# First modulation vectors of a two-layer encoder trunk: conditions as the stationary operand, or weight blocks as the stationary operand

## The chip, the cores and the metric

The kernel runs on one core of a Trainium2 chip. The metric is device time in microseconds (us); it is given as the median of several runs. A profile of one execution gives the start and length of every instruction.

## What is computed

The trunk has two layers, run for a prompt of 512 tokens and a sample of 32 tokens that share all weights. Each layer scales and shifts its normalised input by vectors that come from a per-sequence condition `c`:

```python
mod = (jax.nn.silu(c) @ w_ada + b_ada).reshape(B, N_MOD, 1, D)      # D = 1024, N_MOD = 9
h = rmsnorm(x, norm_g[0]) * (1 + mod[:, 1]) + mod[:, 0]
x = x + 0.5 * mod[:, 2] * swiglu(h, w_up1, w_down1)
```

After that come a mixing block (pooling, retention, gates) and a second feed-forward block, with `mod[:, 3]` to `mod[:, 8]`. Only `mod[:, 0]` and `mod[:, 1]` of layer 0, that is the first 2048 of 9216 columns of `w_ada[0]`, are touched by the change. They are the only modulation vectors that must be there before the first big matrix product can begin.

## The kernel before

Tokens are held as columns: `x[:, kk, t]` has 128 features on the partitions, `KD` = 8 groups `kk` of features, and 544 tokens in two halves of 272 columns. Every large product splits both operands into a rounded high part and a low part, and runs three matmuls for one (hi*hi, hi*lo, lo*hi). Weights come as blocks of 1 MB in two slots `raw[0]`, `raw[1]`. ACT (ScalarE) makes `w_hi`, DVE (VectorE) makes `w_lo`, both in a routine `split`, and TensorE uses them. There is one program for each engine, in a fixed order, tied together by semaphores.

Start of the program, in the order of TensorE's program:

1. The two conditions (16 rows of 128) are transposed into `ps_mod`; ACT takes the silu, DVE copies it to `c_by`, a 128x2 operand for each of the 8 feature groups.
2. `direct_rows(0)`: one chunk of 512 columns of `w_ada`. The weights arrive in 16 pieces of 512 KB (4 chunks, 4 pieces `kp` each, two feature groups `e` in a piece) in a ring of 5 buffers (`FIRST_RING`), loaded by the SP queue. SP may load piece n only when TensorE has counted `ada_used` up to n - 4, so that the buffer is free.
3. 40 transposes (L594, L596) bring `x_in` into the feature layout, paced by DVE's copies out of PSUM (L1342, L1343); four more transposes (L600, L603) bring the bias and norm vectors.
4. `direct_rows(1)` and `direct_rows(2)`.
5. `column_sum` for all `kk` (L579, 32 matmuls of 272 columns): the sums of squares for the RMS norm. ACT then takes the root (L879), DVE the reciprocal (L1242) and the low parts of the first two weight blocks (L1166, L1296, L1298).
6. `direct_rows(3)` and `turn_rows`, and then the first feed-forward block, whose first unit (L509) follows `h` feature group by feature group.

`direct_rows` keeps the 128x2 condition operand stationary and moves 512 weight columns past it, so its result is two rows of 512 numbers. ACT copies these to `mod_row` (`copy_row`, L851), and `turn_rows` transposes 16 pieces of 128 of them into columns of `ps_mod` (L568). DVE then adds the bias and forms the coefficients (`shift_scale`: L1209, L1218, L1220), and `make_h` starts with them (L1249).

The later modulation sets go another way, which the change leaves as it is: DVE multiplies and adds weight rows by the condition (L1188), and TensorE sums over the partitions with `ada_acc` as the stationary operand and one moving column (`mods`, L545). 8 calls in a row make 16 pairs of a weight load and a matmul in the trace, since a float32 product that is no transpose goes through TensorE in two passes.

Of the kernel before, what the change touches and what calls it, by code (L numbers as in the profile page):

```python
# [7 lines left out]
ALU = mybir.AluOpType  # L8
ACT = mybir.ActivationFunctionType
# [3 lines left out]
P = 128  # L13
# [4 lines left out]
KD = D // P  # L18
# [37 lines left out]
RING = 3  # L56
DIRECT = 16
FIRST_RING = 5

# [42 lines left out]
def trunk_kernel(nc, x_prompt, x_sample, c_prompt, c_sample, cache_pool, state_ret, w_ada, b_ada,  # L104
# [4 lines left out]
    with ctx:  # L109
        def sb(name, shape, dt=F32, stack=ctx):  # L110
            return stack.enter_context(nc.sbuf_tensor(name, [P, *shape], dt))

        def sem(name):
            return ctx.enter_context(nc.semaphore(name))
# [11 lines left out]
        c_silu = sb("c_silu", [2 * KD])  # L126
        c_by = sb("c_by", [KD, 2])
        mod_s = sb("mod_s", [24, 2])
        coef = sb("coef", [SETS, 3, KD, 2])
        s_old = sb("s_old", [HEADS, DK])  # L130
        s_new = [sb(f"s_new{p}", [2, DK]) for p in range(2)]
# [6 lines left out]
        with ExitStack() as st:  # L138
            rows_in = sb("rows_in", [DEPTH, 2, P], stack=st)
            x_in = sb("x_in", [TOK, D], stack=st)  # L140
            y_out = sb("y_out", [2, D], stack=st)
            mod_row = sb("mod_row", [4, 512], stack=st)
            c_rows = sb("c_rows", [P], stack=st)
            more_raw = [sb(f"more_raw{n}", [2, 512], stack=st) for n in range(FIRST_RING - RING)]
        with ExitStack() as st:
# [3 lines left out]
        with ExitStack() as st:  # L149
            q = sb("q", [HEADS, T], stack=st)  # L150
            with ExitStack() as st2:
                k = sb("k", [HEADS, T], stack=st2)
# [16 lines left out]
        ps_mod = ctx.enter_context(nc.psum_tensor("ps_mod", [P, 512], F32))  # L169
        ps_misc = ctx.enter_context(nc.psum_tensor("ps_misc", [P, 512], F32))  # L170
        ps_sum = ctx.enter_context(nc.psum_tensor("ps_sum", [P, 2, 512], F32))

        ident = const[:, K_ID:K_ID + P]
# [15 lines left out]
        ada_used = sem("ada_used")  # L189
# [5 lines left out]
        rows_t = sem("rows_t")  # L195
        rows_copied = sem("rows_copied")
        c_ok = sem("c_ok")
        row_copied = sem("row_copied")
        rows_turned = sem("rows_turned")
        acted_ok = sem("acted_ok")  # L200
        u_ready = sem("u_ready")
        x_squared = sem("x_squared")
# [46 lines left out]
        def mod_cols(s, j=0, n=24):  # L249

            return ps_mod[:, 48 * s + 2 * j:48 * s + 2 * (j + n)].rearrange("p (j g) -> p j g", g=2)

        first_raw = ada_raw + more_raw

        def first_bank(c):

            return (ps_misc[:, :], ps_sum[:, 0, :], ps_misc[:, :], ps_mod[:, :])[c]

        def ada_source(layer, c, kp):

# [198 lines left out]
        def _(pe):  # L459
# [4 lines left out]
            mm = pe.matmul  # L464
# [82 lines left out]
                                  start=True, stop=True)  # L547
                last.then_inc(mods_summed, 1)

            def direct_rows(c):  # L550

                if c == 0:
                    pe.wait_ge(c_ready, 1)
                if c == 2:
                    pe.wait_ge(row_copied, 1)
                for kp in range(4):
                    n = 4 * c + kp
                    pe.wait_ge(ada_first[n % FIRST_RING], 16 * (n // FIRST_RING + 1))
                    for e in range(2):
                        last = mm(first_bank(c)[0:2, :], c_by[:, 2 * kp + e, :], first_raw[n % FIRST_RING][:, e, :],  # L560
                                  start=(kp == 0 and e == 0), stop=(kp == 3 and e == 1))
                    last.then_inc(ada_used, 1)

            def turn_rows():

                pe.wait_ge(row_copied, DIRECT // 4)
                for j in range(DIRECT):
                    last = pe.matmul(mod_cols(0, j, 1)[:, 0, :], mod_row[0:2, j // 4, (j % 4) * P:(j % 4 + 1) * P],  # L568
                                     ident[0:2, 0:2], is_transpose=True, start=True, stop=True)
                last.then_inc(rows_turned, 1)  # L570
                ada.step(DIRECT)

            def column_sum(kk, *hfs):

# [2 lines left out]
                for hf in hfs:  # L577
# [3 lines left out]
                    if kk == KD - 1:  # L581
# [3 lines left out]
            pe.wait_ge(c_landed, 16 * 2)  # L585
            pe.matmul(ps_mod[:, 0:2 * KD], c_rows[0:2 * KD, :], ident[0:2 * KD, 0:2 * KD], is_transpose=True,
                      start=True, stop=True).then_inc(c_turned, 1)
            direct_rows(0)
            pe.wait_ge(x_landed, 16 * 2)
            for kk in range(KD):  # L590
                p = kk % 2
                take(p)
                for b in range(JB):
                    pe.matmul(acc[:, 2 * p, b * P:(b + 1) * P], x_in[:, b, kk * P:(kk + 1) * P], ident,  # L594
                              is_transpose=True, start=True, stop=True)
                done(p, pe.matmul(acc[:, 2 * p + 1, 0:TS], x_in[0:TS, JB, kk * P:(kk + 1) * P], ident[0:TS, 0:TS],  # L596
                                  is_transpose=True, start=True, stop=True))
            pe.wait_ge(rows_landed, 16 * 6 * DEPTH)
            for layer in range(DEPTH):
                pe.matmul(ps_sum[:, 1, layer * 192:layer * 192 + R_ALL], rows_in[0:R_ALL, layer, 0, :],  # L600
                          ident[0:R_ALL, 0:R_ALL], is_transpose=True, start=True, stop=True)
                n = R_CACHE
                last = pe.matmul(ps_sum[:, 1, layer * 192 + R_ALL:layer * 192 + R_ALL + n], rows_in[0:n, layer, 1, :],  # L603
                                 ident[0:n, 0:n], is_transpose=True, start=True, stop=True)
            last.then_inc(rows_t, 1)
            direct_rows(1)
            direct_rows(2)

            def ffn(todo):
                for half in range(2):  # L610
# [186 lines left out]

            pe.wait_ge(ones_ok, 1)
            pe.wait_ge(rows_copied, 2 * DEPTH)
            pe.wait_ge(row_copied, 2)  # L800
            for kk in range(KD):
                column_sum(kk, 0, 1)
            for layer in range(DEPTH):
                if layer == 0:
                    direct_rows(3)
                    turn_rows()
                ffn(moved(layer, 0))
                layers_begun[0] = 1
                middle()
                ffn(moved(layer, 2))  # L810
# [3 lines left out]
            for t in range(TOK):  # L814
# [3 lines left out]
                p, rows = t % 2, (P if t < JB else TS)  # L818
# [4 lines left out]
                for kk in range(KD):  # L823
                    last = pe.matmul(acc[0:rows, 2 * p + kk // 4, (kk % 4) * P:(kk % 4 + 1) * P],
                                     x[:, kk, t * P:t * P + rows], ident, is_transpose=True, start=True, stop=True)
# [4 lines left out]
        def _(act):  # L830
# [14 lines left out]
            load_vectors(act, 1, rows_landed)  # L845

            layer_of = [0]

            def copy_row(c):
                act.wait_ge(ada_used, 4 * (c + 1))  # L850
                act.activation(mod_row[0:2, c, :], first_bank(c)[0:2, :], ACT.Copy).then_inc(row_copied, 1)  # L851

            def rest_of_const():
                act.dma_start(const[:, K_COS:K_ALL], consts[:, K_COS:K_ALL]).then_inc(const_in, 16)
# [48 lines left out]
            def turn(s, first=False):  # L903

                if not first:
                    last_square(0)
                norm_root(0)
                if first:
                    norm_root(1)
                    split(0)  # L910
                    split(1)
                    copy_row(3)
                    rest_of_const()
                for q in (0, 1):
                    round_h(s, q)
                if not first:
                    last_square(1)
                for q in (2, 3, 4, 5, 6, 7):
                    round_h(s, q)
                    if q == 5 and s != 1 and not first:  # L920
                        split(1)
                if not first:
                    norm_root(1)

            act.wait_ge(c_turned, 1)
            act.activation(c_silu[:, :], ps_mod[:, 0:2 * KD], ACT.Silu).then_inc(c_ok, 1)
            copy_row(0)
            for kk in range(KD):
                pairs[kk % 2].step()

# [2 lines left out]
            for layer in range(DEPTH):  # L933
# [2 lines left out]
                    .then_inc(rows_copied, 1)  # L936
                act.activation(cache_t[:, layer * R_CACHE:(layer + 1) * R_CACHE],
                               ps_sum[:, 1, o + R_ALL:o + R_ALL + R_CACHE], ACT.Copy).then_inc(rows_copied, 1)
            copy_row(1)
            copy_row(2)  # L940

            def down_steps(n, p, last_half):

# [189 lines left out]
        def _(dve):  # L1133
# [5 lines left out]
            def step(ins):  # L1139
                ins.then_inc(dve_step, 1)  # L1140
                steps.step()

            def settled():

                dve.wait_ge(dve_step, steps.at())
# [57 lines left out]

            sets_due = []

            def bias_of(s, layer, j, n):

                for g in range(2):
                    step(dve.tensor_tensor(mod_s[:, j:j + n, g], mod_cols(s, j, n)[:, :, g],  # L1209
                                           vec_t[:, layer * R_ALL + R_B + 24 * s + j:layer * R_ALL + R_B + 24 * s + j + n],  # L1210
                                           ALU.add))
                settled()

            def shift_scale(s, layer):

                bias_of(s, layer, 0, 2 * KD)
                o = layer * R_ALL + R_N + KD * s
                step(dve.tensor_copy(coef[:, s, 0, :, :], mod_s[:, 0:KD, :]))  # L1218
                for g in range(2):
                    step(dve.scalar_tensor_tensor(coef[:, s, 1, :, g], mod_s[:, KD:2 * KD, g], 1.0,  # L1220
                                                  vec_t[:, o:o + KD], ALU.add, ALU.mult))
                settled()
# [79 lines left out]
            def turn(s, before=None):  # L1302

                def second_half(q):
                    if before is not None and q == 0:
                        half_x(1, before)
                if before is not None:
                    half_x(0, before)
                reciprocal_root(0)
                if before is None:  # L1310
                    reciprocal_root(1)
                    split(0)
                    split_second()
                    dve.wait_ge(rows_turned, 1)
                    shift_scale(0, 0)
                make_h(s, 0, second_half)
                if s != 1 and before is not None:
                    split_second()
                if before is not None:
                    reciprocal_root(1)  # L1320
# [17 lines left out]
            for kk in range(KD):  # L1338
                p = kk % 2
# [279 lines left out]
```

## Time and profile before

| | |
|---|---|
| runs | 2570.5, 2573.15, 2575.48 us; median 2573.15 us |
| profiled execution | 2573.15 us, of which the span from first to last instruction is 2571.3 us |
| TensorE busy | 2470.5 us, 96% of the span |
| VectorE, ScalarE, GpSimd busy | 58%, 30%, 10% |
| mean granted TensorE clock | 0.988 of full speed |
| first large product begins | 56.66 us after the start of the span |

The engines are named PE (TensorE's matmuls), PEld (its weight loads, which overlap the matmuls), DVE, ACT, POOL and SP. A busy PE is one whose records cover the time; it is not a PE at its peak. The granted clock is 1.00 at 2.4 GHz and 0.50 at 1.2 GHz; before the first change of level is recorded the profile shows 1.00 whatever the level was.

### The profile page before, as it was taken

Reading aid. Unit: us, or ns where it says so; the run is one execution under the profiler, and the core shown is the slowest. Engines: PE = TensorE matmul, PEld = TensorE weight load, DVE = VectorE, ACT = ScalarE, POOL = GpSimd, SP = SyncE. Lnnn points to the kernel's source line nnn. Section 1 sums busy time; section 2 is a strip of 40 time slices with the busy share of each in tenths; the row PEclk is TensorE's granted clock in tenths of the full one; section 3 lists DMA queues with packets and bytes.
Section 4 is the critical chain, followed back from the end, with each engine's and each line's share of the span. In section 5 each row is a group of like instructions: output and inputs, shape, how many; then the busy total and the mean of one; then the engine's idle time right before and its main releaser. Section 6 shows DMA issues by size and latency. Waiting matters only on the chain. (4 is left out here: it accounts for less than half of the span.)

```text
span 2571.3 us, 42877 instructions
## 1 busy us (share of the span) xinstructions
PE 2470.5 (96%) x19085; PEld 2398.9 (93%) x19085; DVE 1488.7 (58%) x2322; ACT 762.2 (30%) x988; POOL 246.0 (10%) x262
## 2 busy tenths in 40 slices
PE   7999999899899999999999999998889998999998
PEld 3999999888799899999989999998879998999998
DVE  3776775545744677663367777746456556343334
ACT  4322222423422432222342222234233335222223
POOL 2110111200000211000121001011000003000001
PEclk9999999999999999999999999999999999999998
DMA  8455552321223255542245455432112223323322
GB/s 263 146 149 151 171 159 85 92 58 42 65 71 97 85 157 151 151 139 78 79 123 163 134 164 164 132 104 73 41 46 76 83 83 97 85 68 105 92 64 69
DMA packets 401158, 279.92 MB, mean 109 GB/s; under 512 B 10090, under 2 KB 379218, under 8 KB 400846
## 3 DMA queue, kind: packets, MB, share of 16 engines
q1 hardware_dynamic: 379027, 204.73, 27.9%
q0 software_dynamic: 18432, 67.12, 8.5%
q10 hardware_dynamic: 3515, 5.34, 0.6%
q8 instruction: 150, 2.46, 0.4%
q14 instruction: 34, 0.28, 0.0%
HBM read 273.74 MB, written 3.40 MB: 108 GB/s over the span
## 5 line engine op out<-in xcount | busy, mean ns | idle before, releaser
L484 PE MATMUL acc<-h_hi,w_hi 128*128 128x272 f32 x3648 | 1056.0, 289 | 8.0 <-DVE q L1483 3.6
L484 PE MATMUL acc<-h_lo,w_hi 128*128 128x272 f32 x3648 | 1052.8, 289 | 0.0
L484 PE MATMUL acc<-h_hi,w_lo 128*128 128x272 f32 x3648 | 1052.7, 289 | 0.0
L1166 DVE TENSOR_TENSOR w_lo<-raw,w_hi 128x2048 fp32r<-128x2048 f32 x218 | 499.2, 2290 | 351.3 <-ACT w_hi L860 351.2
L484 PEld LDWEIGHTS acc<-h_hi,w_hi 128*128 128x128 f32 x3648 | 689.5, 189 | 10.6 <-issue 9.7
L484 PEld LDWEIGHTS acc<-h_lo,w_hi 128*128 128x128 f32 x3648 | 689.4, 189 | 0.0
L484 PEld LDWEIGHTS acc<-h_hi,w_lo 128*128 128x128 f32 x3648 | 687.8, 189 | 0.0
L860 ACT ACTIVATE w_hi<-raw 128x2048 fp32r<-128x2048 f32 x224 | 427.7, 1910 | 320.2 <-PE acc L484 210.5
L484 PE MATMUL acc<-u_lo,w_hi 128*128 128x272 f32 x1408 | 404.6, 287 | 0.0
L484 PE MATMUL acc<-u_hi,w_lo 128*128 128x272 f32 x1408 | 404.6, 287 | 0.0
L484 PE MATMUL acc<-u_hi,w_hi 128*128 128x272 f32 x1408 | 403.7, 287 | 0.0
L951 ACT ACTIVATE acted<-acc 128x272 f32<-128x272 f32 x176 | 69.9, 397 | 822.9 <-PE acc L484 814.6
L1188 DVE SCALAR_TENSOR_TENSOR ada_acc<-ada_raw,c_by,ada_acc 128x512 f32<-128x512 f32 x448 | 307.6, 746 | 0.3
L1350 DVE TENSOR_TENSOR prod<-acted,acc 128x272 f32<-128x272 f32 x176 | 76.9, 437 | 371.6 <-ACT acted L951 364.9
L484 PEld LDWEIGHTS acc<-u_hi,w_hi 128*128 128x128 f32 x1408 | 265.2, 188 | 0.3
L484 PEld LDWEIGHTS acc<-u_hi,w_lo 128*128 128x128 f32 x1408 | 264.9, 188 | 0.0
L484 PEld LDWEIGHTS acc<-u_lo,w_hi 128*128 128x128 f32 x1408 | 264.6, 188 | 0.0
L402 POOL TENSOR_TENSOR h_lo<-prod,h_hi 128x544 fp32r<-128x544 f32 (+1 forms) x62 | 83.7, 1354 | 1225.9 <-ACT h_hi L873 1225.7
L1327 DVE SCALAR_TENSOR_TENSOR x<-acc,coef,x 128x272 f32<-128x272 f32 (+2 forms) x270 | 93.1, 400 | 136.9 <-PE acc L484 126.6
L444 POOL DMA_DIRECT2D ada_raw<-in_w_ada x128 | 92.6, 724 | 761.7 <-DVE ada_acc L1188 745.9
L872 ACT ACTIVATE prod<-x 128x544 f32<-128x544 f32 (+1 forms) x62 | 38.0, 613 | 189.2 <-issue 174.3
L509 PE MATMUL acc<-h_hi,w_hi 128*128 128x272 f32 x192 | 63.0, 328 | 29.6 <-DVE h_lo L1271 19.9
(189 smaller groups left out, 2549.0 us busy)
## 6 DMA issues: line engine op xcount, KB each, us to landing
raw<-in_w_up SPq DMA_DIRECT2D x176, 512.0 KB, 5.3
ada_raw<-in_w_ada POOLq DMA_DIRECT2D x128, 512.0 KB, 4.2
raw<-in_w_in SPq DMA_DIRECT2D x72, 512.0 KB, 4.7
raw<-in_w_down SPq DMA_DIRECT2D x64, 384.0 KB, 4.2
raw<-in_w_down SPq DMA_DIRECT2D x64, 320.0 KB, 3.4
raw<-in_w_o SPq DMA_DIRECT2D x32, 256.0 KB, 2.9
ada_raw<-in_w_ada SPq DMA_DIRECT2D x10, 512.0 KB, 6.1
raw<-in_w_pool_out SPq DMA_DIRECT2D x16, 256.0 KB, 3.0
```

Source lines behind the costliest of these rows:

```text
L402: pool.tensor_tensor(h_lo[:, n, a:b], square_of(n)[:, a:b], h_hi[:, n, a:b].bitcast(F32), ALU.subtract)\
L444: pool.dma_start(ada_raw[slot][:, :, :], ada_source(l, c, kp)).then_inc(ada_landed[slot], 16)
L484: last = mm(out, ws(a, kk), xs(b, kk), start=(kk == 0 and n == 0), stop=(kk == nk - 1 and n == 2))
L509: last = mm(acc[:, 2 * bank + b, 0:HT], w[c][:, b, kk, :], (h_hi, h_lo)[d][:, kk, cols(hf)], start=(kk == 0 and n == 0), stop=(kk == KD - ...
L860: act.activation(w_hi[p][:, :], raw[p][:, :], ACT.Copy).then_inc(w_rounded, 1)
L872: act.activation(square_of(n)[:, a:b], x[:, n, a:b], ACT.Square)
L951: act.activation(acted[:, p, 0, :], acc[:, 2 * p, 0:HT], ACT.Silu).then_inc(acted_ok, 1)
L1166: dve.tensor_tensor(w_lo[p][:, :], raw[p][:, :], f(w_hi[p][:, :]), ALU.subtract).then_inc(w_split, 1)
L1188: last = dve.scalar_tensor_tensor(to[:, g, :], ada_raw[slot][:, e, :], by, to[:, g, :], ALU.mult, ALU.add)
L1327: last = dve.scalar_tensor_tensor(x[:, n, c:c + b - a], acc[:, 2 * p + hf, a:b], coef[:, s, 2, n, g:g + 1], x[:, n, c:c + b - a], ALU.mult ...
L1350: dve.tensor_tensor(prod[:, p, 0, :], acted[:, p, 0, :], acc[:, 2 * p + 1, 0:HT], ALU.mult).then_inc(acc_free[p], 1)
```

## The change

The weight blocks of the first four chunks become the stationary operand, 128x128 at a time, and the two conditions move past them as 2 columns. The result comes out as columns, so the two rows, ACT's four copies and the 16 transposes go. Each piece `kp` has its own 2 columns of `ps_mod` for each block, and DVE adds the four partial sums (`tensor_reduce`) before the bias.

```diff
+        def first_part(j, kp):
+            c = FIRST_PARTS + (4 * j + kp) * 2
+            return ps_mod[:, c:c + 2]
+        def first_parts():
+            return ps_mod[:, FIRST_PARTS:FIRST_PARTS + 8 * DIRECT].rearrange("p (j k g) -> p j g k", k=4, g=2)
...
-            def direct_rows(c):
+            def direct_columns(c):
                 if c == 0:
                     pe.wait_ge(c_ready, 1)
-                if c == 2:
-                    pe.wait_ge(row_copied, 1)
                 for kp in range(4):
                     n = 4 * c + kp
                     pe.wait_ge(ada_first[n % FIRST_RING], 16 * (n // FIRST_RING + 1))
-                    for e in range(2):
-                        last = mm(first_bank(c)[0:2, :], c_by[:, 2 * kp + e, :], first_raw[n % FIRST_RING][:, e, :],
-                                  start=(kp == 0 and e == 0), stop=(kp == 3 and e == 1))
+                    for b in range(4):
+                        for e in range(2):
+                            last = mm(first_part(4 * c + b, kp), first_raw[n % FIRST_RING][:, e, b * P:(b + 1) * P],
+                                      c_by[:, 2 * kp + e, :], start=(e == 0), stop=(e == 1))
                     last.then_inc(ada_used, 1)
-
-            def turn_rows():
-                pe.wait_ge(row_copied, DIRECT // 4)
-                for j in range(DIRECT):
-                    last = pe.matmul(mod_cols(0, j, 1)[:, 0, :], mod_row[0:2, j // 4, (j % 4) * P:(j % 4 + 1) * P],
-                                     ident[0:2, 0:2], is_transpose=True, start=True, stop=True)
-                last.then_inc(rows_turned, 1)
-                ada.step(DIRECT)
...
-            pe.wait_ge(row_copied, 2)
...
                 if layer == 0:
-                    direct_rows(3)
-                    turn_rows()
+                    direct_columns(3)
+                    ada.step(DIRECT)
...
-            def copy_row(c):
-                act.wait_ge(ada_used, 4 * (c + 1))
-                act.activation(mod_row[0:2, c, :], first_bank(c)[0:2, :], ACT.Copy).then_inc(row_copied, 1)
...
-                    dve.wait_ge(rows_turned, 1)
-                    shift_scale(0, 0)
+                    dve.wait_ge(ada_used, DIRECT)
+                    step(dve.tensor_reduce(mod_first[:, :, :], first_parts(), mybir.AxisListType.X, ALU.add))
+                    settled()
+                    shift_scale(0, 0, mod_first)
```

`FIRST_PARTS` is 256, `mod_first` a new tile of 16x2 numbers for each partition; `direct_rows(0)`, `(1)`, `(2)` become `direct_columns(0)`, `(1)`, `(2)` at their old places, and the calls of `copy_row` are gone.

## Rows read from the trace of the kernel before

**Rows 1.** The page: busy time, share of the span and count of one engine

```profile
PE 2470.5 (96%) x19085; PEld 2398.9 (93%) x19085; DVE 1488.7 (58%) x2322; ACT 762.2 (30%) x988; POOL 246.0 (10%) x262
```

**Rows 2.** Waits from 0 to 75 us: total, times, longest

```profile
DVE rstd L1242 <- ACT rstd L879: 19.8, 1, 19.8
ACT L879 <- PE ps_sum L579: 3.4, 1, 3.4
```

**Rows 3.** Timeline of TensorE's matmuls, start: start us, us, instruction, idle before

```profile
7.17 3.57 PE L560 MATMUL ps_misc<-ada_raw,c_by 128*2 128x512 f32 x4 [3.30 <-DVE c_by L1336]
11.15 2.18 PE L560 MATMUL ps_misc<-ada_raw,c_by 128*2 128x512 f32 x4 [0.41 <-DMA ada_raw<-in_w_ada]
14.66 1.88 PE L560 MATMUL ps_misc<-ada_raw,c_by 128*2 128x512 f32 x4 [1.32 <-DMA ada_raw<-in_w_ada]
16.38 1.88 PE L560 MATMUL ps_misc<-more_raw,c_by 128*2 128x512 f32 x4
18.19 0.66 PE L594 MATMUL acc<-const,x_in 128*128 128x128 f32 x4
...
39.64 0.39 PE L579 MATMUL ps_sum<-h_hi,ones 128*128 128x272 f32 x1
...
43.87 1.88 PE L560 MATMUL ps_mod<-ada_raw,c_by 128*2 128x512 f32 x4
...
46.93 3.60 PE L560 MATMUL ps_mod<-more_raw,c_by 128*2 128x512 f32 x8 [1.19 <-DMA more_raw<-in_w_ada]
```

**Rows 4.** Timeline of DVE, ACT and PE, 45 to 56 us

```profile
45.59 3.74 DVE L1242 RECIPROCAL rstd<-rstd 128x272 f32<-128x272 f32 x2 [19.76 <-ACT rstd L879]
...
52.28 0.59 ACT L851 ACTIVATE mod_row<-ps_mod 2x512 f32<-2x512 f32 x1 [2.75 <-PE ps_mod L560]
...
52.71 1.22 DVE L1298 TENSOR_TENSOR w_lo<-raw,w_hi 128x1024 fp32r<-128x1024 f32 x1
...
52.92 1.16 PE L568 MATMUL ps_mod<-const,mod_row 2*128 2x2 f32 x16 [0.68 <-ACT mod_row L851]
54.12 0.26 DVE L1209 TENSOR_TENSOR mod_s<-ps_mod,vec_t 128x16 f32<-128x16 f32 x2 [0.20 <-PE ps_mod L568]
...
54.77 1.33 DVE L1249 SCALAR_TENSOR_TENSOR tmp<-x,coef,rstd 128x272 f32<-128x272 f32 x3
```

**Rows 5.** Stretches: PE, PEld, DVE, ACT, POOL busy (count), PEclk, DMA share, GB/s

```profile
25.80:39.60 13.80, 13.80 (x33) 2.64 (x32) 0.02 (x1) 5.52 (x13) 6.09 (x5) 1.00 0.72 222
...
56.60:59.50 2.90, 2.84 (x12) 2.88 (x13) 2.90 (x5) 2.08 (x6) 1.74 (x2) 0.50 0.95 378
59.70:64.00 4.30, 4.30 (x37) 4.30 (x36) 4.08 (x11) 3.13 (x10) 1.83 (x2) 1.00 1.19 292
```

**Rows 6.** Timeline of TensorE's weight loads around one `mods` call

```profile
124.13 1.87 PEld L545 LDWEIGHTS ps_mod<-const,ada_acc 128*128 128x128 f32 x16
125.92 0.19 PEld L484 LDWEIGHTS acc<-h_hi,w_hi 128*128 128x128 f32 x1
```

**Rows 7.** Timeline at the low clock: weight loads, and four last transposes

```profile
1852.36 0.33 PEld L484 LDWEIGHTS acc<-w_hi,h_lo 128*128 128x128 f32 x1
1852.57 0.33 PEld L484 LDWEIGHTS acc<-w_hi,h_hi 128*128 128x128 f32 x1
...
2562.13 1.11 PE L824 MATMUL acc<-const,x 128*128 128x128 f32 x4 [1.51 <-DVE x L1564]
```

**Rows 8.** Stretches around a fall, one without, and low ones (columns as Rows 5)

```profile
1803.80:1807.20 3.40, 1.67 (x6) 0.57 (x4) 2.44 (x7) 2.24 (x7) 0.00 (x0) 1.00 0.00 0
1848.20:1851.60 3.40, 2.67 (x19) 2.20 (x18) 0.83 (x4) 0.69 (x2) 0.00 (x0) 1.00 0.01 2
1851.60:1855.00 3.40, 3.40 (x17) 3.40 (x18) 0.81 (x1) 1.91 (x1) 0.00 (x0) 0.50 0.14 39
...
506.70:510.10 3.40, 3.40 (x17) 3.40 (x17) 1.68 (x1) 1.69 (x1) 1.11 (x1) 0.50 0.00 0
```

**Rows 9.** Groups by line and shape, 0 to 60 us: busy us, mean ns

```profile
L1342 DVE COPY x<-acc 128x512 f32<-128x512 f32 x8 | 5.5, 690 | 12.6 <-PE acc L596 12.6
```

More of the change, by code:

```diff
@@ L58 @@
 FIRST_RING = 5
+FIRST_PARTS = 256
 MID = (("pool", 0), ("w", 0), ("qk", 0), ("w", 1), ("win", 0), ("win", 1), ("v", 0), ("w", 0), ("qk", 1),
@@ L128, in trunk_kernel @@
         mod_s = sb("mod_s", [24, 2])
+        mod_first = sb("mod_first", [DIRECT, 2])
         coef = sb("coef", [SETS, 3, KD, 2])
@@ L141, in trunk_kernel @@
             y_out = sb("y_out", [2, D], stack=st)
-            mod_row = sb("mod_row", [4, 512], stack=st)
             c_rows = sb("c_rows", [P], stack=st)
@@ L197, in trunk_kernel @@
         c_ok = sem("c_ok")
-        row_copied = sem("row_copied")
-        rows_turned = sem("rows_turned")
         acted_ok = sem("acted_ok")
@@ L253, in trunk_kernel @@
         first_raw = ada_raw + more_raw
-        def first_bank(c):
-            return (ps_misc[:, :], ps_sum[:, 0, :], ps_misc[:, :], ps_mod[:, :])[c]
+        def first_part(j, kp):
[3 more added lines that the diff above has]
+            return ps_mod[:, FIRST_PARTS:FIRST_PARTS + 8 * DIRECT].rearrange("p (j k g) -> p j g k", k=4, g=2)
         def ada_source(layer, c, kp):
@@ L587, in _ @@
                       start=True, stop=True).then_inc(c_turned, 1)
-            direct_rows(0)
+            direct_columns(0)
             pe.wait_ge(x_landed, 16 * 2)
@@ L605, in _ @@
             last.then_inc(rows_t, 1)
-            direct_rows(1)
-            direct_rows(2)
+            direct_columns(1)
+            direct_columns(2)
             def ffn(todo):
@@ L911, in turn @@
                     split(1)
-                    copy_row(3)
                     rest_of_const()
@@ L926, in _ @@
             act.activation(c_silu[:, :], ps_mod[:, 0:2 * KD], ACT.Silu).then_inc(c_ok, 1)
-            copy_row(0)
             for kk in range(KD):
@@ L938, in _ @@
                                ps_sum[:, 1, o + R_ALL:o + R_ALL + R_CACHE], ACT.Copy).then_inc(rows_copied, 1)
-            copy_row(1)
-            copy_row(2)
             def down_steps(n, p, last_half):
@@ L1204, in _, with bias_of @@
             sets_due = []
-            def bias_of(s, layer, j, n):
+            def bias_of(s, layer, j, n, rows=None):
+                rows = mod_cols(s, j, n) if rows is None else rows
                 for g in range(2):
-                    step(dve.tensor_tensor(mod_s[:, j:j + n, g], mod_cols(s, j, n)[:, :, g],
+                    step(dve.tensor_tensor(mod_s[:, j:j + n, g], rows[:, :, g],
                                            vec_t[:, layer * R_ALL + R_B + 24 * s + j:layer * R_ALL + R_B + 24 * s + j + n],
@@ L1212, in bias_of, with shift_scale @@
                 settled()
-            def shift_scale(s, layer):
-                bias_of(s, layer, 0, 2 * KD)
+            def shift_scale(s, layer, rows=None):
+                bias_of(s, layer, 0, 2 * KD, rows)
                 o = layer * R_ALL + R_N + KD * s
```

## The prediction

> **What bounds the kernel now.** I read the page first. PE is busy 96% of the span [rows 1], and after the start one product follows the other, so time that the start loses or gains moves everything behind it and is not made up. The change touches only the start, so the question is when the first unit (L509) can begin. It begins at 56.66 us.
>
> The waits of the first 75 us say who is late there. DVE's longest wait is for the root, and ACT before it waits for the column sums on PE [rows 2]. So two chains meet at `shift_scale`, and both hang on PE:
>
> - the norm chain: PE does chunk 0, the x transposes, chunks 1 and 2, then the column sums; then come the root and DVE's reciprocals and splits, which end at 52.71 + 1.22 = 53.93 us [rows 3, 4];
> - the modulation chain: PE does chunk 3 to about 52.24 us, then ACT's copy (52.28), then 16 transposes (52.92, 1.16 us); DVE can add the bias at 54.12 us [rows 4].
>
> The second ends only 0.19 us later than the first. Taking the copy and the transposes (1.8 us) off the modulation chain alone can therefore gain 0.2 us at most: DVE isn't free before. What counts is what the change does to PE's rate, since chunks 0 to 2 lie ahead of the column sums in PE's order.
>
> **A piece `kp`, old and new.** Old: two products, each in two passes of 512 columns, 4 matmuls. The 8 pieces of chunks 1 and 2 fill 25.8 to 39.6 us without idle time, 13.8 / 8 = 1.72 us each [rows 5]. New: 4 blocks x 2 groups = 8 products, 16 pairs of a 128x128 weight load and a matmul of 2 columns. The trace has this form: `mods` runs 16 pairs with one moving column in 125.92 - 124.13 = 1.79 us, 0.112 us a pair [rows 6]. Two columns for one add next to nothing. So at the high clock the new piece costs 1.79 us against 1.72: all the streaming that is saved is paid again as weight loads. This gives no gain, and 0.07 us of loss for each piece.
>
> **The clock.** The `mods` row is at the high clock, with 272-column products right before and behind. In the start the narrow matmuls stand alone, piece after piece. What the clock then does is the choice on which this prediction rests. Two stretches speak to it. From 1803.8 to 1807.2 PE is busy 1.67 us and loads weights for 0.57 us; the clock stays high. From 1848.2 to 1851.6 PE is busy 2.67 of 3.4 us and loads weights for 2.20 us; here the clock falls, and the next stretch is low [rows 8]. So neither a high busy share nor busy weight loads held the clock. What ran before the fall was short matmuls, each behind a weight load, at the tail of a retention head; in the other stretch a few long ones. The new code is the extreme of the first kind: a weight load for every 2 columns. I take it that the clock is low during it.
>
> The Trainium skill, "TensorE: Matmul & The Clock Gate", section "Why this matters for your kernels", asks only to keep TensorE continuously busy and without idle gaps to get and hold the full clock. Read so, the new stream would hold it; the fall at 1851.6 us happened at a busy share of 78%, which speaks against that reading. It is the first rival below.
>
> At the low clock weight loads start 1852.57 - 1852.36 = 0.21 us apart [rows 7], and the four final transposes, 128x128 stationary and 128 moving, take 1.11 us against 0.66 us for four at the high clock [rows 3, 7]. Neither row is a narrow pair at the low clock, and none exists; from below the pair costs the 0.112 us of rows 6, from above 2 x 0.112 = 0.224. I take 0.215, nearest to the spacing of the loads, so 3.45 us for a piece.
>
> **The sum, step by step.**
>
> 1. Chunk 0 (+3.4 us). The first piece takes 3.57 us now already, since PE starts low [rows 3], and the new one the same. Then: piece 1 from its landing, 11.15, to 14.6; piece 2 (landed 14.66) to 18.1; piece 3 to 21.6. The x transposes start at 18.19 now, so 3.4 later.
> 2. The transposes, 18.2 to 25.8 us now, run at the high clock. At the low one four cost 1.11 - 0.66 = 0.45 us more, so 8 groups and the vector transposes some +4. PE works densely here, and the clock may rise midway: +1.7. I take +2.8.
> 3. Chunks 1 and 2: 8 pieces at 3.45 = 27.6 instead of 13.8 us, +13.8; if the clock had risen, one or two pieces still run at 1.8 before it falls, +10.5. I take +12.
> 4. Column sums, 32 matmuls in 4.1 us now. Low, matmuls of this width are 0.23 us apart (12 in 2.84 us) and high 0.12 (37 in 4.30) [rows 5]. Low stretches under dense work last 2.9 us in rows 5 and 3.4 in rows 8, and from 506.7 to 510.1 PE is fully busy and still low [rows 8]. So all low +3.2, a rise after some 3 us +1.4; I take +2.0.
>
> The norm chain is thus 3.4 + 2.8 + 12 + 2.0 = 20.2 us later, and DVE is free at 53.93 + 20.2 = 74.1 us.
>
> 5. Chunk 3 starts at 43.87 + 20.2 = 64.1. Now it takes until 52.24, with 1.19 us of waiting for a load [rows 3]. That load no longer waits: SP asks for piece n when piece n - 5 is used, and the pieces between now take twice as long. Two pieces high, two low: 3.6 + 6.9 = 10.5 us, so 74.6 us (71.3 all high, 77.9 all low). Against DVE's 74.1 the later one is 74.6.
> 6. The `tensor_reduce` takes 128 numbers a partition to 32. Nothing in the trace is like it; below is L1209's 16 elements out of PSUM (0.13 us each of two), above the 512-element copy at 0.69 us [rows 4, 9]. In proportion to the elements, 0.28; with the wait for its own result 0.35. So the bias starts at 75.0 us instead of 54.12: +20.9. ACT's four copies are off the path and gain nothing: PE waits for them only before the turn.
> 7. The first unit. Now PE starts it low and rises at 59.6 us, 2.9 us in [rows 5]. It may stay low for longer, 3 to 6 us; each low product costs 0.1 us more, less what it would have waited for `h`. I take +0.6 (0 to +1.2).
>
> Sum: +21.5 us. The profiled execution took 2573.15 us, the same as the median, so the forecast is 2594.6 us. All lower ends together (3.4 + 1.7 + 10.5 + 1.4 + 0.3) give +17, all upper ones (3.6 + 4 + 13.8 + 3.2, chunk 3 all low +3, reduce +0.7, unit +1.2) +29; if the clock falls, 2590 to 2602 us. Nothing hides any of it: the loads come earlier relative to PE, and later stages are PE's.
>
> **Rivals.**
>
> - *The clock holds* (not slower). For it: PE is without idle time in the new stream, and every `mods` call kept the clock. Against it: the fall at 1851.6 [rows 8]. Then steps 1 to 4 are eleven times 0.07 us, step 5 is hidden behind DVE, and step 6 costs 0.35 less the 0.19 of waiting that goes: +0.8 to +1, 2574 us, no change that can be told. It decides from the granted clock between the transposes and the column sums: 1.00 there, and this is the case.
> - *The clock falls, but narrow pairs keep 0.112 us* because weight loads don't slow down. Then a piece stays at 1.8 us at either level; left are the low transposes (+2.8), the low column sums (+2), 0.8 for the pieces, and 0.6 for the unit: +6, 2579 us. Against it: weight loads last 0.33 us at the low clock and 0.19 at the high one [rows 6, 7]. The same page of the Trainium skill, section "LDWEIGHTS (loading the stationary operand)", gives a load's time by its columns alone, 107 ns for 128 as an estimate, with no second figure for the low clock; by that this case would come true.
> - *Narrow pairs are cheaper than `mods` shows.* The 16 turns have 2 columns and take 1.16 us, 0.07 each [rows 4]. At that price a piece costs 1.1 us, and chunks 1 and 2 would save 0.6 x 8 = 5 us, as far as the loads keep up: 2568 us. Against it: the turns are transposes of 2 rows in one pass; the `mods` row has the exact form.
>
> **Chances.** The clock falls and the pair doubles 0.85; falls with cheap loads 0.04; holds 0.08; cheaper pairs 0.03. The time is that of the first. The range: 2590 to 2602 for the first case, but its low side is where a partly held clock or cheap pairs would lead, so I go down to 2585 us; up to 2602. It leaves out the other three and some of the first. About 0.2% (5 us) is what the measurement can tell. Slower 0.87, within 0.2% 0.10, faster 0.03.
>
> **What the profile after would show.** Right: the granted clock 0.50 through most of `direct_columns(1)` and `(2)`, weight loads some 0.21 us apart, column sums from about 58 us, first unit from about 77 us, DVE's wait for the root near 38 us, and no difference behind that. Step 3 is wrong if the clock is 1.00 there; step 5 is wrong if DVE stands long between its last split and the reduce, or if a piece of chunk 3 waits for its load. The prediction fails as a whole if a later stage was bound by something that the late start lets catch up.

## The result, and the profile after

| | before | changed |
|---|---|---|
| median | 2572.66 us (5 runs, 2570.50 to 2575.48) | 2597.17 us (5 runs, 2588.74 to 2598.74) |
| span of the profiled execution | 2571.3 us | 2595.3 us |
| ratio | | 1.0084, 95% interval 1.0073 to 1.0095 |

The changed kernel is slower by 24.5 us; forecast were 21.5 us, and 2594.6 us (2585 to 2602). That difference of the medians makes a ratio of 1.0095, the upper end of the interval: three of the five runs of the changed kernel lie between 2597 and 2599 us, the other two at 2592.83 and 2588.74. The two profiled executions differ by 24.0 us in their spans.

The timeline of TensorE's matmuls of the changed kernel, which answers to [rows 3]; L563 is the new product, L588 and L590 are the x transposes, L573 the column sums, L513 the first unit. A pair is one weight load and its matmul, so a piece has 16 of them:

```profile
7.10 3.57 PE L563 MATMUL ps_mod<-c_by,ada_raw 128*128 128x2 f32 x16 [3.35 <-DVE c_by L1324]
11.42 7.07 PE L563 MATMUL ps_mod<-c_by,ada_raw 128*128 128x2 f32 x32 [0.75 <-DMA ada_raw<-in_w_ada]
18.35 3.55 PE L563 MATMUL ps_mod<-c_by,more_raw 128*128 128x2 f32 x16
21.76 1.09 PE L588 MATMUL acc<-const,x_in 128*128 128x128 f32 x4
...
30.75 1.11 PE L588 MATMUL acc<-const,x_in 128*128 128x128 f32 x4
...
33.37 3.57 PE L563 MATMUL ps_mod<-c_by,more_raw 128*128 128x2 f32 x16
36.80 10.38 PE L563 MATMUL ps_mod<-c_by,ada_raw 128*128 128x2 f32 x48
47.04 6.97 PE L563 MATMUL ps_mod<-c_by,more_raw 128*128 128x2 f32 x32
53.87 6.96 PE L563 MATMUL ps_mod<-c_by,ada_raw 128*128 128x2 f32 x32
60.69 0.57 PE L573 MATMUL ps_sum<-h_hi,ones 128*128 128x272 f32 x1
...
66.55 1.84 PE L563 MATMUL ps_mod<-c_by,ada_raw 128*128 128x2 f32 x16
68.25 4.07 PE L563 MATMUL ps_mod<-c_by,more_raw 128*128 128x2 f32 x32
72.19 3.55 PE L563 MATMUL ps_mod<-c_by,ada_raw 128*128 128x2 f32 x16
79.47 0.56 PE L513 MATMUL acc<-h_hi,w_hi 128*128 128x272 f32 x1 [3.73 <-DVE h_lo L1257]
```

One piece of 16 pairs has two prices here. In chunks 0, 1 and 2 it takes 3.4 us: the 48 pairs from 36.80 to 47.04 are 0.213 us apart. The first piece of chunk 3 takes 68.25 - 66.55 = 1.70 us, 0.106 us a pair. The last takes 3.55 again. The transposes take 11.6 us, to 33.37, where they took 7.6 before. The clock did not fall on the way: by these spacings it was low from the first piece on, and rose only in the column sums.

DVE's timeline of the changed kernel, to be read beside [rows 4]:

```profile
68.36 3.74 DVE L1228 RECIPROCAL rstd<-rstd 128x272 f32<-128x272 f32 x2 [35.43 <-ACT rstd L868]
...
75.48 1.22 DVE L1284 TENSOR_TENSOR w_lo<-raw,w_hi 128x1024 fp32r<-128x1024 f32 x1
76.61 0.28 DVE L1301 TENSOR_REDUCE mod_first<-ps_mod 128x32 f32<-128x128 f32 x1
76.93 0.26 DVE L1195 TENSOR_TENSOR mod_s<-mod_first,vec_t 128x16 f32<-128x16 f32 x2
```

L1301 is the new reduce, and L1195 adds the bias, the first step of `shift_scale`. The reduce follows the last split without idle time, since chunk 3 had ended at 72.19 + 3.55 = 75.74 us. So the norm chain sets the start, and it is late because the column sums on PE are.

Two stretches of the changed kernel within chunk 3, with the columns of [rows 5]. The code is the same in both, and the granted clock is recorded:

```profile
66.60:71.30 4.70, 4.70 (x45) 4.70 (x44) 2.91 (x2) 4.69 (x5) 0.00 (x0) 1.00 0.50 157
71.50:75.70 4.20, 4.20 (x21) 4.15 (x20) 4.17 (x4) 0.80 (x1) 0.00 (x0) 0.50 0.56 226
```

45 pairs in 4.70 us at the full clock, 21 in 4.20 at half of it (a pair cut by an edge counts as one). So some 45 of the 64 pairs of chunk 3 ran high, nearly three of its four pieces. The first recorded level of this run begins at 64.6 us; before it the profile prints 1.00 for all stretches, and the level is read from the spacing. Behind the first unit nothing differs: the first product behind it (L484 before, L488 after) begins at 64.08 us before and at 88.10 us after, 24.0 us apart, like the spans. The two rows, of before and of after:

```profile
64.08 0.29 PE L484 MATMUL acc<-h_hi,w_hi 128*128 128x272 f32 x1
```

```profile
88.10 0.29 PE L488 MATMUL acc<-h_hi,w_hi 128*128 128x272 f32 x1
```

### The profile page after: what moved, and what is told of

Same layout as the page of the kernel before. It is cut to its first block and busy times, and to the rows that moved or that the text cites. A ratio compares the mean times of both kernels' runs of the same rounds, so it can differ in the third digit from the quotient of the medians.

```text
span 2595.3 us, 43224 instructions
## 1 busy us (share of the span) xinstructions
PE 2496.2 (96%) x19261; PEld 2447.5 (94%) x19261; DVE 1489.9 (57%) x2323; ACT 759.9 (29%) x984; POOL 246.2 (9%) x262
## 5 line engine op out<-in xcount | busy, mean ns | idle before, releaser
L488 PE MATMUL acc<-h_hi,w_hi 128*128 128x272 f32 x3648 | 1055.1, 289 | 8.5 <-ACT rstd L1040 3.8
L488 PE MATMUL acc<-h_hi,w_lo 128*128 128x272 f32 x3648 | 1053.1, 289 | 0.0
L488 PE MATMUL acc<-h_lo,w_hi 128*128 128x272 f32 x3648 | 1051.6, 288 | 0.0
L488 PEld LDWEIGHTS acc<-h_hi,w_hi 128*128 128x128 f32 x3648 | 688.6, 189 | 11.0 <-issue 10.2
L488 PEld LDWEIGHTS acc<-h_lo,w_hi 128*128 128x128 f32 x3648 | 688.8, 189 | 0.0
L488 PEld LDWEIGHTS acc<-h_hi,w_lo 128*128 128x128 f32 x3648 | 687.1, 188 | 0.0
L488 PE MATMUL acc<-u_hi,w_hi 128*128 128x272 f32 x1408 | 405.1, 288 | 0.0
L488 PE MATMUL acc<-u_hi,w_lo 128*128 128x272 f32 x1408 | 405.0, 288 | 0.0
L488 PE MATMUL acc<-u_lo,w_hi 128*128 128x272 f32 x1408 | 403.9, 287 | 0.0
L488 PEld LDWEIGHTS acc<-u_hi,w_hi 128*128 128x128 f32 x1408 | 265.1, 188 | 0.3
L488 PEld LDWEIGHTS acc<-u_lo,w_hi 128*128 128x128 f32 x1408 | 265.1, 188 | 0.0
L488 PEld LDWEIGHTS acc<-u_hi,w_lo 128*128 128x128 f32 x1408 | 264.8, 188 | 0.0
L513 PE MATMUL acc<-h_hi,w_hi 128*128 128x272 f32 x192 | 63.6, 331 | 30.9 <-DVE h_lo L1257 21.3
```

The lines of the kernel that those rows point to most:

```text
L488: last = mm(out, ws(a, kk), xs(b, kk), start=(kk == 0 and n == 0), stop=(kk == nk - 1 and n == 2))
L513: last = mm(acc[:, 2 * bank + b, 0:HT], w[c][:, b, kk, :], (h_hi, h_lo)[d][:, kk, cols(hf)], start=(kk == 0 and n == 0), stop=(kk == KD - ...
```

## Experiments

Theory A: the narrow matmuls let the clock fall, and with it the price of every pair doubles. Theory B: a row of lone weight loads costs 0.213 us a pair by itself, and the clock is a side effect. Theory C: the time goes into other waits.

**The same weight loads with 128 moving columns** (`wide128`). The conditions are columns 0 and 1 of a tile whose other 126 columns hold a constant. The products of those fall into columns of `ps_mod` that a later product overwrites or that nobody reads, so the regions lie in the order in which they are computed, and DVE sums chunk by chunk:

```diff
-            c = FIRST_PARTS + (4 * j + kp) * 2
-            return ps_mod[:, c:c + 2]
+            c = FIRST_PARTS + (16 * (j // 4) + 4 * kp + j % 4) * 2
+            return ps_mod[:, c:c + WIDE]
...
-                                      c_by[:, 2 * kp + e, :], start=(e == 0), stop=(e == 1))
+                                      c_wide[:, 2 * kp + e, :], start=(e == 0), stop=(e == 1))
...
+                    for c in range(4):
+                        step(dve.tensor_reduce(mod_first[:, 4 * c:4 * c + 4, :], first_parts(c), mybir.AxisListType.X,
+                                               ALU.add))
```

> As the changed kernel, with the same weight loads and the same number of matmuls, but each moves 128 columns past the weights instead of 2: the two conditions and 126 columns of a constant, whose products fall into columns that a later product overwrites or that nobody reads; DVE sums the chunks in four small reductions. Theory A (narrow matmuls let the clock fall, and a pair of load and matmul doubles from 0.107 to 0.213 us): with wide ones the clock stays high after the start, a pair costs 0.107 to 0.112 us, chunks 1 and 2 take 14.2 us instead of 27.3, the transposes 7.6 instead of 11.6; time 2574 to 2576 us, within 0.2% of the kernel before. Theory B (a row of lone weight loads costs 0.213 us a pair by itself, or the loads of the buffers do it, and the clock is a side effect): pairs stay at 0.213 us, time 2595 us or more. Theory C (the loss lies in another order of waits, not in the pairs): 2590 us or more, with high clock.

Measured: 2574.18 us (10 runs) against 2575.16 us for the kernel before on the same chip, ratio 1.000 (0.9991 to 1.0010). From its timeline of matmuls, the first two pieces of chunk 0, then chunks 1 and 2:

```profile
7.15 3.78 PE L565 MATMUL ps_mod<-c_wide,ada_raw 128*128 128x128 f32 x16 [3.33 <-DVE c_wide L1330]
11.31 2.05 PE L565 MATMUL ps_mod<-c_wide,ada_raw 128*128 128x128 f32 x16 [0.39 <-DMA ada_raw<-in_w_ada]
...
26.18 2.05 PE L565 MATMUL ps_mod<-c_wide,more_raw 128*128 128x128 f32 x16
28.07 5.52 PE L565 MATMUL ps_mod<-c_wide,ada_raw 128*128 128x128 f32 x48
33.42 3.74 PE L565 MATMUL ps_mod<-c_wide,more_raw 128*128 128x128 f32 x32
37.00 3.74 PE L565 MATMUL ps_mod<-c_wide,ada_raw 128*128 128x128 f32 x32
```

Chunks 1 and 2 as one stretch, with the columns of [rows 5]:

```profile
26.20:40.60 14.40, 14.40 (x130) 14.40 (x130) 0.00 (x0) 4.90 (x12) 6.06 (x5) 1.00 0.70 213
```

The 48 pairs are now (33.42 - 28.07) / 48 = 0.111 us apart. With 64 times the columns a pair takes half the time. This kernel too begins at the low clock (3.78 us for the first piece), but its recorded level is 1.00 from 10.9 us on, until PE waits for the first unit. The whole loss is gone, with every weight load and transfer of the changed kernel still there, in the same order: B and C fall.

**32 and 64 moving columns** (`wide32`, `wide64`; `WIDE` is 32 or 64, nothing else changes).

> The same with 32 moving columns instead of 128 (still more than ten times the 2 columns of the changed kernel, weight loads unchanged). Theory A, if 32 columns a load are still too little work for the array: pairs at 0.213 us in chunks 1 and 2, time 2590 to 2599 us. If any widening helps (the width matters little and something else in the wide kernel does it): 2574 to 2576 us.

> As the kernel with 128 moving columns, with 64 of them: same loads, same count of matmuls. The pair at the high clock is set by its weight load (0.107 us) in either. Theory A says only that the time is one of two: about 2575 us if 64 columns a load hold the clock, 2590 to 2599 us if they don't, and that the spacing of the weight loads in chunks 1 and 2 (0.107 or 0.213 us) goes with it. A time between the two, with evenly spaced loads, would be against it.

Measured, one run each: 2597.99 us and 2594.78 us, like the changed kernel. The 48 pairs in chunks 1 and 2 of the one with 64:

```profile
36.83 10.45 PE L565 MATMUL ps_mod<-c_wide,ada_raw 128*128 128x64 f32 x48
47.07 7.04 PE L565 MATMUL ps_mod<-c_wide,more_raw 128*128 128x64 f32 x32
```

10.24 / 48 = 0.213 us a pair, evenly. There are two prices here and none between: of the four widths tried only 128 came out of the low clock in chunk 0. That is not the same as keeping a high clock. Chunk 3 follows the column sums, during which the clock rose in the changed kernel and in both of these, and there 64 columns kept it:

```profile
66.83 1.89 PE L565 MATMUL ps_mod<-c_wide,ada_raw 128*128 128x64 f32 x16
68.56 3.74 PE L565 MATMUL ps_mod<-c_wide,more_raw 128*128 128x64 f32 x32
72.13 1.95 PE L565 MATMUL ps_mod<-c_wide,ada_raw 128*128 128x64 f32 x16
```

The pieces cost 1.7 to 1.8 us, 0.11 us a pair, and the row of the last has 1.95 us, where it has 3.55 with 2 columns and 3.60 with 32. So the same stream of 64 columns ran at either level, at the one at which it began. This is one execution, and 7.2 us of it.

**Chunk 0 alone in the new form** (`chunk0_narrow`; chunks 1 to 3 keep rows, copies and turns; chunk 3's rows use another PSUM bank).

```diff
-            direct_rows(0)
+            direct_columns(0)
...
-                for j in range(DIRECT):
+                for j in range(4, DIRECT):
```

> The kernel before, with chunk 0 alone in the new form; chunks 1 to 3 move rows, and are copied and turned as before. Theory A: chunk 0 ends 3.5 us later, the transposes run at the low clock (+4 us), and the wide rows of chunk 1 begin low and bring the clock back within about two pieces (+2 to +4 us, a piece 3.4 instead of 1.72); column sums and chunk 3 as before; in all +9 to +12 us, 2582 to 2585 us. Theory B (pairs cost 0.213 us whatever the clock, nothing carries over): +3.5 us, 2576 us. Rival that chunk 0 is hidden behind the landing of its weights: no change.

Measured: 2583.76 us against 2575.16, ratio 1.0034 (1.0021 to 1.0047), +8.6 us: inside the expected times, just under the expected difference, and with an interval of +5.4 to +12.1 us that leaves out B's +3.5. Its timeline of matmuls after chunk 0, and one row of chunk 3:

```profile
22.02 1.09 PE L616 MATMUL acc<-const,x_in 128*128 128x128 f32 x4
...
33.62 3.38 PE L582 MATMUL ps_sum<-more_raw,c_by 128*2 128x512 f32 x4
36.84 5.31 PE L582 MATMUL ps_sum<-ada_raw,c_by 128*2 128x512 f32 x12
...
57.19 5.26 PE L582 MATMUL ps_misc<-more_raw,c_by 128*2 128x512 f32 x8 [2.15 <-DMA more_raw<-in_w_ada]
```

The part that isn't the change's own is the larger one. Chunk 0 ends 3.8 us later, at 22.02 instead of 18.19. The transposes, untouched, last 11.6 us instead of 7.6, and the first piece of rows takes 3.2 us instead of 1.72. From the second piece on (three in 5.3 us) the old price is back. That answers B: the low clock is carried into other work. Up to the column sums these parts make 9.3 us. Chunk 3 was expected as before and was not: PE waits 2.15 us for a load there instead of 1.19, and its two middle pieces take 5.26 us instead of 3.60, partly at the low clock. This execution, at 2587.20 us, is the slowest of six, so how much of that is in the median isn't shown.

**Chunk 0 wide, chunks 1 to 3 narrow** (`wide_chunk0`), the complement, made from the 128-column kernel:

```diff
+                width = 2 if c else WIDE
...
-                                      c_wide[:, 2 * kp + e, :], start=(e == 0), stop=(e == 1))
+                                      c_wide[:, 2 * kp + e, 0:width], start=(e == 0), stop=(e == 1))
```

> The 128-column kernel, with 128 moving columns in chunk 0 alone and 2 in chunks 1 to 3: the part of the changed kernel that the run with chunk 0 alone narrow leaves out. Theory A: chunk 0 and the transposes as in the kernel before; chunks 1 and 2 begin at the high clock, one or two pieces run at 1.7 us, the rest at 3.4, so +10 to +13.5 us; column sums +1.5 to +2; chunk 3 ends near the splits or up to 2 us behind them; in all +12 to +16 us, 2587 to 2590 us. With the +8.6 us of chunk 0 alone that adds up to about the +24 us of the whole change. If the clock holds once it is high and pieces follow without idle time, no change: 2575 us. If the effects overlap (whoever goes low first pays for all), the whole +24 us less the 7 us of chunk 0 and the transposes is 17 us or more.

Measured: 2586.04 us against 2572.20, ratio 1.0053 (1.0036 to 1.0070), +13.8 us, 1 us below what was expected for the median and inside the range for the difference. Here the clock is recorded from 10.2 us on. Matmuls, and then stretches:

```profile
26.12 2.57 PE L566 MATMUL ps_mod<-c_wide,more_raw 128*128 128x2 f32 x16
28.55 10.38 PE L566 MATMUL ps_mod<-c_wide,ada_raw 128*128 128x2 f32 x48
```

```profile
25.90:29.00 3.10, 3.10 (x21) 3.01 (x20) 0.23 (x2) 2.79 (x6) 3.02 (x3) 0.72 0.00 0
29.00:35.00 6.00, 6.00 (x30) 6.00 (x30) 0.00 (x0) 2.35 (x8) 3.27 (x3) 0.50 0.56 168
35.00:53.00 18.00, 18.00 (x85) 18.00 (x86) 0.00 (x0) 0.00 (x0) 0.00 (x0) 0.50 0.90 260
```

This is the direct picture of the mechanism. PE comes out of the transposes at the full clock, begins the narrow pairs without idle time, and is at half clock before the first piece is over: a mean of 0.72 over the first stretch puts the fall at 29.0 - (1 - 0.72) x 3.1 / 0.5 = 27.3 us. It is low for all 24 us of the next two stretches, at a busy share of 100%. The two halves give 8.6 + 13.8 = 22.4 us of the whole change's 24.5; the intervals of the three, of 3 to 4 us either way, allow equality.

**Chunk 3 alone in the new form** (`chunk3_narrow`; the 12 turns of the other chunks move ahead of it, ACT's last copy and 4 turns go).

```diff
-                    direct_rows(3)
                     turn_rows()
+                    direct_columns(3)
```

> The kernel before, with chunk 3 alone in the new form; the 12 turns of the other chunks move ahead of it, and ACT's last copy and 4 turns go from the end. Theory A: chunk 3 begins at the high clock and ends between 52.2 and 56 us, as the clock holds for two or three of its four pieces; 0 to +2.5 us, which the timing can hardly tell from no change. If the end of the modulation chain was what the change should have gained on: -1.8 us. Theory B: four pieces at 3.4 us, end at 57.6 us or later, +4 us or more.

Measured: 2575.66 us against 2575.16, ratio 1.0007 (0.9998 to 1.0016). The profiled execution, with a span of 2574.9 us, was one of low clock for most of the chunk:

```profile
45.00:48.90 3.90, 2.42 (x22) 2.31 (x22) 2.96 (x2) 3.89 (x5) 0.00 (x0) 1.00 1.04 383
49.10:58.40 9.30, 9.27 (x44) 9.18 (x44) 5.11 (x4) 0.75 (x1) 0.00 (x0) 0.50 0.94 331
```

Chunk 3 ended at 58.4 us, later than the 52.2 to 56 us expected, and the bias began at 58.79 instead of 54.12. That end alone would fit B, which put it at 57.6 us or later. But B has one price, and here are two: 22 pairs in 2.42 busy us at the full clock and 44 in 9.27 at half. The median over ten runs is 0.5 us above before (-0.5 to +4.1), with B's +4 at the upper edge. That fewer pieces run low in other executions would explain why the median shows so little of the 4.7 us; it isn't shown, since one was profiled. The tail that the change removes, a copy and turns, gives no gain here either; 1.8 us were to come if it set the start.

**A version meant to gain**: the 128-column form with chunk 2 behind the column sums, and the old form with the same move; the first two weight blocks of the feed-forward are asked for two pieces earlier in both.

```diff
-                        if n == 12:
+                        if n == 10:
...
-            direct_columns(2)
...
+                    direct_columns(2)
                     direct_columns(3)
```

> The 128-column kernel with chunk 2 moved behind the column sums (and the first two weight blocks of the feed-forward asked for two pieces of w_ada earlier). The norm chain then has 7 us to spare, and the modulation chain sets the start of the first unit, without ACT's last copy and the turns. Theory A with chains as read: column sums from about 33.5 us, chunk 3 ends at 51 to 52.5 us, bias at 51.5 to 53 us instead of 54.1; 2570 to 2573 us, a gain of 1 to 2.5 us, at the edge of what can be measured. If the loads of w_ada are what ends chunk 3, no gain: 2574 us or more.

> The kernel before, with the same move of chunk 2 and of the two loads; copies and turns stay. The modulation chain ends with copy and turn, 1.8 us behind chunk 3: bias at 53.3 us or later instead of 54.1, a gain of 0 to 1 us, no change that can be told. The difference to the 128-column kernel with the same move is what the new form's tail is worth once it is on the path: about 1.5 us.

Measured against 2574.40 us: 2575.68 us, ratio 1.0011 (1.0002 to 1.0020), and 2574.59 us, ratio 1.0000 (0.9991 to 1.0009). No gain; the first is even slower by 0.1%. Its expected gain of 1 to 2.5 us was wrong; the case named beside it, that loads of `w_ada` end chunk 3, is the one that came. The second came as expected, but the new form's tail, which was to be worth about 1.5 us here, shows no gain: by the medians the new form is 1.1 us slower than the old one with the same move. In the 128-column version DVE is free at 48.0 us, as meant, but chunk 3 isn't done:

```profile
47.55 1.95 PE L565 MATMUL ps_mod<-c_wide,more_raw 128*128 128x128 f32 x16
51.96 2.66 PE L565 MATMUL ps_mod<-c_wide,more_raw 128*128 128x128 f32 x16 [2.45 <-DMA more_raw<-in_w_ada]
54.41 3.01 PE L565 MATMUL ps_mod<-c_wide,ada_raw 128*128 128x128 f32 x16
```

PE waits 2.45 us for a piece of `w_ada`. SP had begun four loads of the next feed-forward blocks at 45.77 us, because the splits that free their slots now end earlier. That these took the bandwidth from the awaited piece is not shown, and they can't be the whole reason: in the old form with the same move SP begins them at 45.89 us, and no matmul of its chunk 3 waits. Behind the wait the last pieces run partly low (2.66 and 3.01 us). The bias begins at 57.98 us in this execution, of 2579.27 us; five of the eleven runs are that slow (2577.90 to 2580.54), the other six lie at 2573.57 to 2575.68.

## Why the prediction was right, step by step

The decision was right in direction and cause, though what was called a fall was a clock that never rose before the column sums. The steps, each as the difference of the two profiled executions:

1. *Chunk 0, +3.4.* Measured 21.76 - 18.19 = +3.6 [rows 3].
2. *The transposes, +2.8, between a rise midway (+1.7) and all low (+4).* Measured (33.37 - 25.82) - 3.57 = +4.0: all low, the upper end. The clock did not rise in 11.6 us of transposes.
3. *Chunks 1 and 2, +12, between +10.5 and +13.8.* Measured (60.69 - 39.64) - 7.55 = +13.5. Since the clock had not risen in step 2, no piece ran high.
4. *Column sums, +2.0.* DVE's reciprocal begins 68.36 - 45.59 = 22.8 us later [rows 4]; less the 21.05 up to their start, +1.7.
5. *Chunk 3 ends 0.5 us behind the splits.* It ended 1 us before them, 75.74 against 76.70, and the term is 0. Both chains were late by the same 22.7 to 22.8 us instead of 20.2; the difference is chunk 3 itself, 75.74 - 66.55 = 9.2 us instead of 10.5, since nearly three pieces ran high and not two.
6. *The reduce, 0.28 and 0.35 with its wait.* 0.28 us, and 0.32 to the bias. With the 0.19 of waiting that went, the bias is 76.93 - 54.12 = 22.8 us later, against +20.9.
7. *The first unit, +0.6, between 0 and +1.2.* It begins 22.8 us late and ends 24.0 late: +1.2.

The mechanism was right and one size off: step 2, with step 3 hanging on it, 2.7 us in all. Of the rest, step 7 was 0.6 us too small, step 5 0.5 and step 4 0.3 too large, so that the sum was 2.5 us short of the 24.0. Steps 1 and 6 were within 0.2 us. Errors that cancelled one another are thus small, under 1 us, and the range did not hold by luck. The pair at the low clock was put at 0.215 us and measured at 0.213; at the high clock 0.112 and 0.106.

Two readings in the prediction were wrong without harm. DVE's wait for the root was put near 38 us; by its own steps 3 and 4 it is 19.8 + 12 + 2.0 = 33.8 us, since DVE waits only from the end of the transposes, and it was 35.43. And the spacings 0.23 and 0.12 us of step 4 give 3.5 us for 32 matmuls, not 3.2; the timelines have 0.227 and 0.126, which give 3.2. The sign by which the rival of the held clock was to be known, a granted clock of 1.00 between the transposes and the column sums, could not decide: it is printed there, but nothing is recorded before 64.6 us.

The choice on which all rested, between a stream of narrow matmuls that holds the clock and one that doesn't, is settled by the runs with 2 and 128 columns and by the recorded fall in the complement. The rival of the held clock had the right time for a held clock, as the 128-column kernel shows: 2574 us. The Trainium skill, "TensorE: Matmul & The Clock Gate", section "Why this matters for your kernels", asks to keep TensorE continuously busy for the full clock; here 18 us at 100% busy were at half clock, so the measurement decides against reading "busy" as in the profile's busy share.

The second rival, weight loads that cost the same at either level, falls with the two stretches of chunk 3. The same page of the Trainium skill, section "LDWEIGHTS (loading the stationary operand)", makes it an estimated 107 ns for 128 columns: the spacing of the pairs agrees at the full clock (0.106 us) and is twice that at half. The third, pairs at 0.07 us, falls too: in the changed kernel 16 pairs in a row took never less than 1.70 us, 0.106 a pair.

Open: the changed kernel's five runs spread over 10 us, the kernel before's over 5. Runs in which the clock rose during the transposes would be faster by up to the 5.6 us between the ends of steps 2 and 3, which would fit; but only one was profiled, so this is not shown.

## What to carry to other kernels

Count a stationary-weights product with few moving columns by its weight loads, not by its columns, and look in the trace for a narrow product that stands alone before believing a price taken from one between wide products: here the two differ by a factor of two. A busy PE does not prove a fast PE; look at the spacing of equal instructions and the granted clock, and count what a low clock costs the untouched work that follows (the transposes, the column sums and the first unit were 6.9 of 24 us here). And find the chain that ends first and the one that ends last before removing a tail: by the rows of the kernel before, the copy and turns were worth 0.2 us.

## What the runs showed of the hardware that was not expected

- More columns can be faster: in chunks 1 and 2, 16 pairs with 128 moving columns took 1.78 us, at the full clock, and with 2, 32 or 64 they took 3.4 us, at half. In chunk 3, behind the column sums, 16 pairs with 64 columns took 1.73 us.
- A run of transposes with 128x128 stationary and 128 moving columns kept the full clock where it began high (7.6 us in the kernel before), and stayed low for 11.6 us where it began low, in the changed kernel, with 32 and with 64 columns, and in the one with chunk 0 alone narrow. So the level depended on what had come before. The wide rows behind them brought the clock back within one piece (33.62 to 36.84 us).
